# Interleaving the three weight groups of the recurrent mixer of a two-layer decoder trunk

### Which function is being tuned?

```python
def odd_mixer(u, li, h0, conv0):
    o = li // 2
    bsz, t_len, _ = u.shape
    g, xr = jnp.split(u @ w_in_odd[o], 2, axis=-1)
    x_ext = jnp.concatenate([conv0.astype(xr.dtype), xr], axis=1)
    xc = causal_conv(x_ext, conv_w[o], conv_b[o]).astype(f32)
    xb = xc.reshape(bsz, t_len, N_BLK, BW)
    r = jax.nn.sigmoid(jnp.einsum('btnc,ncd->btnd', xb, w_a[o].astype(f32)).reshape(bsz, t_len, D_RNN) + b_a[o])
    i = jax.nn.sigmoid(jnp.einsum('btnc,ncd->btnd', xb, w_x[o].astype(f32)).reshape(bsz, t_len, D_RNN) + b_x[o])
    log_a = -LRU_C * r * jax.nn.softplus(-lru_lambda[o].astype(f32))
    a = jnp.exp(log_a)
    b = jnp.sqrt(-jnp.expm1(2.0 * log_a)) * (i * xc)
    h = linear_scan(a, b, h0.astype(f32))
    y = (h.astype(u.dtype) * jax.nn.gelu(g)) @ w_out_odd[o]
    return y, h[:, -1], x_ext[:, -(CONV_W - 1):]
```

### Which lines change?

The 15 chunks of the mixer are put in one mixed order, with the loads, the splits and the products following it: a block product comes one or two chunks after the projection that feeds it, and two gate chunks stand between blocks 2 and 3. ScalarE, VectorE and GpSimd get explicit orders of their pieces. The decays, roots and scans go in two groups, tiles 0 to 5 and 6 to 9; the sample states of a group are computed in one piece; the zeroing of the history no longer stands behind the eight multiplications that keep the normalized activations, which are spread over the stage. The products of the old convolution rows move into the channel mixer before, and the transposes of the state rows behind the first chunk of the output projection.

```diff
+MIX = [("oinx", 0), ("oinx", 1), ("oinx", 2), ("wax", 0), ("oinx", 3), ("wax", 1), ("oinx", 4), ("wax", 2), ("oing", 0),
+       ("oing", 1), ("wax", 3), ("wax", 4), ("oing", 2), ("oing", 3), ("oing", 4)]
+NEARLY = 6
...
-    stage("oinx", 5, 8, 256, 2)
-    stage("wax", 5, 4, 256, 4)
-    stage("oing", 5, 8, 256, 2)
+    for name, k, uses in (("oinx", 8, 2), ("wax", 4, 4), ("oing", 8, 2)):
+        st[name] = Stage(name, 5, k, 256, uses)
+        st[name].chunks, st[name].groups = [], []
+        order.append(st[name])
+    for name, c in MIX:
+        s = st[name]
+        s.chunks.append(stage.c)
+        s.groups.append([one.g + m for m in range(s.uses)])
+        stage.c += 1
+        one.g += s.uses
...
-        mu, rstd, tv = (at(n, [P, 2, HT], O_L + (4 + i) * HTB) for i, n in enumerate(["mu", "rstd", "tv"]))
+        mu, tv = (at(n, [P, 2, HT], O_L + (4 + 2 * i) * HTB) for i, n in enumerate(["mu", "tv"]))
+        rstd = nc.alloc_sbuf_tensor_at("rstd", [P, 2, HT], F32, offset=CN0 + (C_MASK + 1408) * 4)
...
-                if r < 3:
-                    ln_keep(r)
                 if r == 1:
-
-                    pool.wait_ge(ulo_ready, 8 + 16 * 2)
                     pool.memset(xr[:, :, 0:3], 0.0).then_inc(zero_ready, 1)
                     settled(pool, zero_ready)
-                    for t in range(KR):
+                    pool.wait_ge(us_lo, 2 * r + 2)
+                    pool.wait_ge(rstd_ready, 2 * r + 2)
+
+                    def low_xc(t):
                         pool.wait_ge(xch, t + 1)
                         pool.tensor_tensor(XL[:, t], xc[:, t], XH[:, t].bitcast(F32), ALU.subtract).then_inc(xcl, 1)
                         settled(pool, xcl)
-                    s = st["wax"]
-                    for t in range(KR):
-                        g = s.g0 + 2 * (t - t % 2) + 3
+
+                    def gated_inputs(t):
+                        g = st["wax"].groups[t // 2][3]
                         wait_filled(pool, g)
                         link(pool.tensor_tensor(xc[:, t], XH[:, t].bitcast(F32), XL[:, t].bitcast(F32), ALU.add))
                         pool.wait_ge(freed[(g - 1 + t % 2) % NGRP], (g - 1 + t % 2) // NGRP + 1)
                         pool.tensor_tensor(xc[:, t], xc[:, t], isb[t % 2][:], ALU.mult).then_inc(ix_ready, 1)
                         settled(pool, ix_ready)
+                    low_xc(0)
+                    low_xc(1)
+                    for b in range(5):
+                        if b < 4:
+                            low_xc(2 * b + 2)
+                            low_xc(2 * b + 3)
+                            keep_normalized(2 * b)
+                            keep_normalized(2 * b + 1)
+                        gated_inputs(2 * b)
+                        gated_inputs(2 * b + 1)
...
+            def conv_input(t):
+                g = st["oinx"].groups[t // 2][t % 2]
+                wait_filled(act, g)
+                if t == 0:
+                    act.wait_ge(zero_ready, 1)
+                nc.scalar.activation(xr[:, t, 3:3 + SEQ].rearrange("p (a b) -> p a b", a=2), ps(g)[:, :, 0:HALF], ACT.Identity)
+                nc.scalar.activation(xc[:, t], pT(g), ACT.Identity, scale=OT[:, t, 35:36],
+                                     bias=OT[:, t, 36:37]).then_inc(cv0, 1)
+                settled(act, cv0)
+
+            def gates(b):
                 for m in range(2):
-                    t = 2 * c + m
-                    g = s.g0 + t
+                    t, g = 2 * b + m, st["wax"].groups[b][m]
                     wait_filled(act, g)
-                    if t == 0:
-                        act.wait_ge(zero_ready, 1)
-                    nc.scalar.activation(xr[:, t, 3:3 + SEQ].rearrange("p (a b) -> p a b", a=2), ps(g)[:, :, 0:HALF], ACT.Identity)
-                    nc.scalar.activation(xc[:, t], pT(g), ACT.Identity, scale=OT[:, t, 35:36],
-                                         bias=OT[:, t, 36:37]).then_inc(cv0, 1)
-                    settled(act, cv0)
-                    if t == 5:
-                        act.wait_ge(kept_n, 16)
-                    if t >= 1:
-                        high_xc(t - 1)
-                    if t >= 2:
-                        keep(1, t - 2)
-            high_xc(KR - 1)
-
-            s = st["wax"]
-            for b in range(s.n):
-                for m in range(2):
-                    t, g = 2 * b + m, s.g0 + 4 * b + m
-                    wait_filled(act, g)
-                    if t == 0:
-                        act.wait_ge(for_store, 8)
+                    act.wait_ge(cv_ready, t + 1)
                     free(nc.scalar.activation(rT[:, t], pT(g), ACT.Sigmoid, bias=OT[:, t, 37:38]), g)
                     act.wait_ge(freed[g % NGRP], g // NGRP + 1)
                 for m in range(2):
-                    t, g = 2 * b + m, s.g0 + 4 * b + 2 + m
+                    t, g = 2 * b + m, st["wax"].groups[b][2 + m]
                     wait_filled(act, g)
                     if t >= 2:
                         act.wait_ge(ix_ready, t - 1)
                     free(nc.scalar.activation(isb[m][:], pT(g), ACT.Sigmoid, bias=OT[:, t, 38:39]), g)
                     act.wait_ge(freed[g % NGRP], g // NGRP + 1)
-                hi(s.c0 + b + 2)
-            s = st["oing"]
-            for t in range(KR):
+
...
+            p0 = st["oinx"].c0
+            conv_input(0)
+            conv_input(1)
+            hi(p0 + 2)
+            high_xc(0)
+            conv_input(2)
+            high_xc(1)
+            conv_input(3)
+            hi(p0 + 3)
+            high_xc(2)
+            conv_input(4)
+            high_xc(3)
+            conv_input(5)
+            hi(p0 + 4)
+            high_xc(4)
+            gates(0)
+            hi(p0 + 5)
+            high_xc(5)
+            keep(1, 0)
+            keep(1, 1)
+            conv_input(6)
+            conv_input(7)
+            hi(p0 + 6)
+            high_xc(6)
+            gates(1)
+            hi(p0 + 7)
+            high_xc(7)
+            keep(1, 2)
+            keep(1, 3)
+            conv_input(8)
+            conv_input(9)
+            hi(p0 + 8)
+            high_xc(8)
+            gates(2)
+            hi(p0 + 9)
+            high_xc(9)
+            for t in range(NEARLY):
+                decays(t)
+                if t == 3:
+                    hi(p0 + 10)
+            for t in range(NEARLY):
+                roots(t)
+            hi(p0 + 11)
+            gates(3)
+            hi(p0 + 12)
+            keep(1, 4)
+            keep(1, 5)
+            gates(4)
+            hi(p0 + 13)
+            for t in range(NEARLY, KR):
+                decays(t)
+            for t in range(NEARLY, KR):
+                roots(t)
+            hi(p0 + 14)
+            keep(1, 6)
+            keep(1, 7)
...
-                    act.wait_ge(y_ready, t - 3 if t < 6 else t - 1)
+                    act.wait_ge(ix_ready, KR)
+                    if t >= 6:
+                        act.wait_ge(y_ready, t - 5)
...
+                    if l == 0 and hf == 1:
+                        conv_history()
...
+            def convolve(t):
+                g = st["oinx"].groups[t // 2][t % 2]
+                dve.wait_ge(cv0, t + 1)
+                free(v.tensor_copy(xrS[:, t].rearrange("p (a b) -> p a b", a=2), ps(g)[:, :, HALF:HT]), g)
+                dve.wait_ge(freed[g % NGRP], g // NGRP + 1)
+                v.tensor_copy(OS[:, t, 0:3], xr[:, t, SEQ:SEQ + 3])
+                link(v.tensor_tensor(smpl(xc[:, t]), smpl(xc[:, t]), tS[:, 0, t].rearrange("p (a b) -> p a b", a=2), ALU.add))
+                for j in range(3):
+                    ins = v.scalar_tensor_tensor(tok(xc[:, t]), xr[:, t, j:j + SEQ].rearrange("p (a b) -> p a b", a=2),
+                                                 OT[:, t, 32 + j:33 + j], tok(xc[:, t]), ALU.mult, ALU.add)
+                    if j < 2:
+                        link(ins)
+                ins.then_inc(cv_ready, 1)
+                settled(dve, cv_ready)
+
+            def gate_argument(t):
                 dve.wait_ge(a_ready, t + 1)
                 v.scalar_tensor_tensor(qT[:, t], asq[t % 2][:], 1.0, qT[:, t], ALU.add, ALU.mult).then_inc(q_ready, 1)
                 settled(dve, q_ready)
-                if t in (0, 2, 5, 7):
-                    tg = (0, 2, 5, 7).index(t)
-                    g = s.g0 + tg
-                    wait_filled(dve, g)
-                    if tg == 2:
-                        dve.wait_ge(ix_ready, KR)
-                    free(v.tensor_copy(gate_buf(tg)[:], pT(g)), g)
-                    dve.wait_ge(freed[g % NGRP], g // NGRP + 1)
-                if t == 5:
-                    lo(s.c0 + 2)
-            for t in range(KR):
+
...
+            def raw_gate(t):
+                g = st["oing"].groups[t // 2][t % 2]
+                wait_filled(dve, g)
+                free(v.tensor_copy(gate_buf(t)[:], pT(g)), g)
+                dve.wait_ge(freed[g % NGRP], g // NGRP + 1)
+
+            def driven(t):
```

(222 more changed lines are left out.)

3 lines of the change are left out of this document (removed).

### Where does the old version spend its time?

One profiled execution on the slowest core, in us unless ns is written; L12 is line 12 of the kernel. 1 busy time (PEld: TensorE's weight loads), 2 busy tenths in 40 slices (PEclk: granted clock), 3 DMA queues, 4 the chain that ended last, 5 costly groups with the idle time before them and its releaser, 6 DMA issues.

```text
span 1616.1 us, 29286 instructions
## 1 busy us (share of the span) xinstructions
PE 1444.6 (89%) x12160; PEld 1379.3 (85%) x12160; DVE 796.9 (49%) x1215; ACT 518.4 (32%) x692; POOL 314.3 (19%) x274
## 2 busy tenths in 40 slices
PE   5799978884779899999999977897889999999997
PEld 4799966663569799999999967797889999999996
DVE  2623236766554743333333677449676233332346
ACT  0311143323113333212222335584334332132224
POOL 2000020002035420000001642543355000000044
PEclk8899988995659899999999998898999999999998
DMA  9431297774513032243322401221341323423111
GB/s 338 149 105 53 84 321 248 275 248 129 162 27 105 1 105 72 65 121 108 92 68 77 144 1 40 92 86 33 95 131 53 97 59 94 131 79 87 54 55 54
DMA packets 216190, 175.19 MB, mean 108 GB/s; under 512 B 8967, under 2 KB 184828, under 8 KB 215940
## 3 DMA queue, kind: packets, MB, share of 16 engines
q1 hardware_dynamic: 214096, 169.72, 34.0%
q0 software_dynamic: 1840, 3.79, 0.9%
q10 hardware_dynamic: 140, 0.09, 0.0%
HBM read 168.01 MB, written 5.63 MB: 107 GB/s over the span
## 4 chain that ended last, share of the span: by engine, by line
PE 50%; DVE 11%; ACT 3%; issue 2%; POOL 1%; ACTq 0%; DVEq 0%; POOLq 0%
PE ps L2296 41%; PE ps L2321 4%; PE ps L2305 3%; DVE gn L1864 2%; PE ps L2511 1%; DVE wlo L1664 1%; DVE xc L1981 1%; DVE UL L1871 1%; DVE rstd L1837 1%; ACT whi L1035 1%; POOL xT L799 1%; DVE qT L2010 0%; ACT aT L1276 0%; DVE stmp L2011 0%; DVE tv L1829 0%
## 5 line engine op out<-in xcount | busy, mean ns | idle before, releaser
L2296 PE MATMUL ps<-UH,whi 128*128 128x260 f32 x1840 | 373.2, 284 | 32.1 <-DVE wlo L1664 32.1
L2296 PE MATMUL ps<-UH,wlo 128*128 128x260 f32 x1840 | 372.8, 284 | 0.0
L2296 PE MATMUL ps<-UL,whi 128*128 128x260 f32 x1840 | 372.3, 284 | 0.0
L1035 ACT ACTIVATE whi<-raw 128x2048 fp32r<-128x2048 f32 (+3 forms) x104 | 177.9, 1711 | 457.1 <-PE ps L2296 416.8
L2296 PEld LDWEIGHTS ps<-UH,whi 128*128 128x128 f32 x1840 | 285.8, 190 | 33.6 <-DVE wlo L1664 30.9
L2296 PEld LDWEIGHTS ps<-UH,wlo 128*128 128x128 f32 x1840 | 285.8, 190 | 0.0
L2296 PEld LDWEIGHTS ps<-UL,whi 128*128 128x128 f32 x1840 | 285.0, 190 | 0.0
L1664 DVE TENSOR_TENSOR wlo<-raw,whi 128x2048 fp32r<-128x2048 f32 (+3 forms) x104 | 223.2, 2146 | 96.1 <-ACT whi L1035 95.5
L1918 DVE TENSOR_TENSOR hb<-ps,silb 128x520 f32<-128x520 f32 x44 | 30.8, 699 | 268.3 <-PE ps L2296 248.3
L758 POOL COPY accS<-xT 128x520 f32<-128x520 f32 x4 | 2.5, 624 | 608.8 <-DVE xT L1796 608.8
L2296 PE MATMUL ps<-HL,whi 128*128 128x260 f32 x484 | 97.4, 282 | 0.0
(11 more groups left out here) (484 smaller groups left out, 2597.9 us busy)
## 6 DMA issues: line engine op xcount, KB each, us to landing
raw<-in_w_ada SPq DMA_DIRECT2D x96, 512.0 KB, 6.7
raw<-in_w_ffn_in SPq DMA_DIRECT2D x88, 512.0 KB, 4.8
raw<-in_w_in_even SPq DMA_DIRECT2D x24, 512.0 KB, 4.7
raw<-in_w_ffn_out SPq DMA_DIRECT2D x32, 384.0 KB, 3.9
raw<-in_w_ffn_out SPq DMA_DIRECT2D x32, 320.0 KB, 3.3
raw<-in_w_in_odd SPq DMA_DIRECT2D x20, 512.0 KB, 4.1
raw<-in_w_out_odd SPq DMA_DIRECT2D x16, 320.0 KB, 3.5
raw<-in_w_out_even SPq DMA_DIRECT2D x8, 512.0 KB, 7.2
```

Source lines behind the costliest of these rows:

```text
L1035: ins = nc.scalar.activation(whi[w % 2][:, 0:f], raw[c % NRAW][:, 0:f], ACT.Identity)
L2296: ins = T.matmul(ps(g)[:, hf, 0:HT], wt(k, m), x[:, k, hf], start=(k == 0 and wt is wh and x is xh), stop=(k == s.k - 1 and wt is wl_))
```

### How long did it take before?

| what | value |
|---|---|
| median of 3 runs | 1618.72 us (1614.92 to 1622.03) |
| the profiled execution's own time | 1617.96 us |
| its span | 1616.1 us |
| TensorE matmul busy in the span | 1444.6 us (89%) |
| VectorE, ScalarE, GpSimd busy | 796.9, 518.4, 314.3 us |
| mean granted TensorE clock | 0.925 of full speed |

### What happened to the run time?

Faster: a run takes 1.7% less time than it did.

The changed kernel takes 1592.01 us (1587.03 to 1596.16), against 1619.7 us for the kernel before on the same chip: a ratio of 0.9834, interval 0.9816 to 0.9851, or 27.7 us less. The gain is 1.7%, clear of the interval. The profiled execution took 1592.41 us.

The account below looks back on a forecast made before the run. The prediction took the mixer to be bound by the order of the other engines' work, not by TensorE. An earlier start of 13 us plus 41 us of loss less 24 staying gave 30 us gained: 1589 us, range 1577 to 1604.

Parts of the forecast that it names:

- TensorE is not the limit in the mixer: Between first two projection chunks and output projection, TensorE waits for weights' low parts 29.9 us, gates 5.8, state rows 4.0.
- the third chunk would start near 963.5 us, 13 us earlier: Third projection chunk: zeroing history before eight GpSimd multiplications and splitting after one tile start it at 963.5, not 977.19 us.
- block products fill TensorE while tiles are convolved: Mixer convolutions: block products, which before started only after all ten tiles, occupy TensorE meanwhile; no size of its own.
- six of ten tiles are scanned before the last gate chunks: Mixer's end: six tiles' scans no longer wait until after all blocks; no size of its own.
- the sum: Whole gain: 13 us of earlier start plus 41 us of waits and lower clock, less 24 us that stay, 30 us.
- 24 us of loss would stay against 128 us of products: Third chunk to output projection's first chunk: 128 us of matmuls took 169.5; of 41 us loss about 24 stay.
- an early start carries to the end: Third chunk to mixer's end: the sum counts the earlier start's 13 us in full, without stating this as a step.
- The way to the slower side: Each chunk's split queues behind work awaiting another engine: 13 handovers cost 65 us against 39.7, about 1644 us; slower 0.04.
- 17 of order: Stage after the third chunk: 41 us of waits and lower clock, less the 24 us estimated to stay.

### Why the forecast held, and which of its steps did not

The main cause of the 27 us: the mixer was held up by the order in which the other engines serve TensorE. Doing the decays, roots and scans of the ten tiles in two groups, the first of them while gate and block products are left, is the part without which nearly all is lost. With one group in place of two, and the mixed order of chunks kept, the kernel took 1613.66 us against 1592.01 changed and 1619.27 before, and TensorE stood 26.0 us before a gate chunk, for a gelu that came after all ten tiles' decays and roots. The second part is the earlier start: with the old start put back, the changed kernel took 1602.10 us, so the start is worth 10.1 us and the rest of the change, the order above all, 17.2 us. Not shown is what two groups would bring in the old order of the chunks, and what the smaller pieces bring by themselves: the sample states in one piece and the later transposes of the state rows, for which TensorE had waited 4.0 us.

- That TensorE is not the limit in the mixer: right. Its idle time between the third projection chunk and the output projection's second chunk fell from 27.3 to 18.1 us, and 4.7 us more came from the clock: a mean of 0.95 of full speed was granted there in place of 0.90, as TensorE worked at the lower of its two levels for some 14 us in place of 23, behind three long waits in place of five.
- That the third chunk would start near 963.5 us, 13 us earlier: right in size: 964.81 us, 12.4 earlier. The reasons named were not all of them. Zeroing the history first and splitting after one tile, done alone in the old order, brought the third chunk only to 971.58 us and the time to 1612.96 us. The prediction did not see that the eight GpSimd multiplications, put behind the zeroing, would then run beside the first convolution. The change spreads them out; with them put back in one piece at that place, the first convolution's three multiply-adds took 5.23 us in place of 2.33, and the third chunk started 4.2 us later.
- That block products fill TensorE while tiles are convolved: this is the step that failed. With all five projection chunks first and blocks 0 to 2 behind them the kernel took 1596.93 us, so putting blocks among the projection chunks brings 4.9 of some 27 us. The 29.9 us of waits for low parts were read as if they lay among the convolutions. Of them 14.7 lay ahead of the third chunk, 1.6 among the convolutions behind it, and 13.5 ahead of gate chunks, as TensorE's timeline in the kernel before shows:

```profile
1004.43 0.51 PE L2296 MATMUL ps<-UH,whi 128*128 128x260 f32 x2 [1.64 <-DVE wlo L1664]
...
1058.92 0.51 PE L2296 MATMUL ps<-UH,whi 128*128 128x260 f32 x2 [2.02 <-DVE wlo L1664]
...
1098.95 0.80 PE L2296 MATMUL ps<-UH,whi 128*128 128x260 f32 x2 [5.16 <-DVE wlo L1664]
...
1118.33 0.80 PE L2296 MATMUL ps<-UH,whi 128*128 128x260 f32 x2 [6.31 <-DVE wlo L1664]
```

- That six of ten tiles are scanned before the last gate chunks: right. The sixth tile's scan ends at 1074.5 us, 21.8 us before the last gate chunk starts. The step is worth much more than the one sentence it got, 21.7 us with the mixed order kept, and the sum did not price it by itself.
- That 24 us of loss would stay against 128 us of products: it was 27 us (155.5 - 128). Of the places, 4 us before the third gate chunk was 4.79, 7 before the fifth was 3.53, and the 5 among the convolutions were 7.7, where block products waited for PSUM that a convolution had still to read. The 8 us left for the end and the lower clock were about 11. TensorE stood still 18.1 us in all; the rest is lower clock and, for about 1 us, the transposes of the state rows.
- That an early start carries to the end: right in the new order (13.8 us at the third chunk, 12.0 at the output projection). In the old order it is open.
- The way to the slower side, 5 us at each of 13 handovers: TensorE's waits for convolutions, low parts and late gelus add up to 19.1 us (7.7 + 5.8 + 3.5 + 2.1), not 65.

So 13 us of start and 17 of order were forecast, and the traces show 12.4 and 14.0. The total came out near because the walk through the new orders had the right critical places at the end of the stage, and in part by luck, as one place was forecast 3.5 us too long and another 2.7 us too short. The block products were named as one of three gains without a price, and bring little.

### What carries over to other kernels?

When several engines serve TensorE in program order, look first for the last consumer: the piece that frees PSUM or closes a dependent chain at the stage's end, and split the long elementwise work into groups so that part of it runs while products are left. Mixing the products without grouping that work made the stretch longer (178.2 against 169.5 us). When a piece of GpSimd work is moved off one wait, look at what VectorE does at the place where it lands.

### What did the hardware show that was not expected?

VectorE and GpSimd slow each other down, and the prediction put no price on it. A multiply-add of 128x512 takes 0.75 to 0.76 us by itself and about 1.74 us beside GpSimd's multiplications (5.23 us for three). The 0.998 us of the prediction was a mean over both: in the kernel before, single ones took 0.75 to 1.69 us. A split of 128x2048 goes from 2.29 to 3.26 us. The scans, 0.691 and 0.752 us on average in the kernel before, where they ran free of GpSimd, took 1.242 and 1.264 us in the changed kernel, where they run beside the gated inputs and the products with the gelus.

The Trainium skill, page "SBUF — State Buffer", section "Who interferes with whom", says that a VectorE instruction with two inputs in SBUF contends with a GpSimd instruction that reads SBUF. These numbers agree with it. The same page of the Trainium skill, section "SBUF: two separate sides", says that whichever of the two starts first holds the shared ports for its whole instruction, and the other blocks. A multiplication of GpSimd that met the split took 3.22 us in place of 1.29, which agrees. For the shorter multiply-adds the measurement differs: three of them took 5.23 us beside multiplications of 1.31 to 1.65 us, 1.74 us for a pair, while alone a pair takes 1.29 and 0.76 us, 2.05 in sum, so by this measurement a pair overlaps in part.
